# One table for the small inputs, seven buffers for the first modulation weights, output weights loaded during the recurrence, and the expert casts placed anew, in a two-layer hybrid backbone on eight cores

## Chip, cores and metric

The kernel runs on the 8 cores of one Trainium2 chip, the same program on each with its own data: cores 0 to 3 hold four prompt sequences each (1024 tokens a core), cores 4 and 5 one latent sample of 1024 tokens each, and cores 6 and 7 repeat the data of core 0. There is no exchange between cores. The metric is the device time of the slowest core, in microseconds (us).

## The reference

Two trunk layers over tokens of width D = 1024, cut to what matters here:

```python
m = silu(cond) @ w_mod + b_mod             # 6 vectors of 1024 for each layer: "modulation"
h = rmsnorm(x, norm1) * (1 + scale) + shift
# layer 0
u = h @ w_in                               # 1024 x 3584
y_a = b_g * dwconv(c_g * x_a)              # gated short convolution, 512 channels
xc = dwconv(x_b) + lru_conv_b              # 1024 channels, then for 2 directions:
a = exp(-8 * sigmoid(xc @ wa + ba) * softplus(-lam))
hf = scan(a, sqrt(1 - a * a) * sigmoid(xc @ wi + bi) * xc)   # "recurrence"
x = x + gate * (concat(y_a, (hf + hb) * gelu(g)) @ w_out)    # 1536 x 1024
x = x + gate * swiglu(norm(x), w_gate, w_up, w_down)         # hidden width 2816
# layer 1
y_c = attention(...)                       # 8 heads, keys of 128 + 64, 1536 positions
y_d = x0 * irfft(rfft(x1 * v) * rfft(filter))                # "Hyena", 512 channels
x = x + gate * (concat(y_c, y_d) @ w_out)
gates = top2(softmax(norm(x) @ w_router + b_router))         # 8 experts
x = x + gate * sum_e gates[e] * swiglu_e(norm(x))            # hidden width 1408
y = rmsnorm(x, final_norm)
```

All inputs and weights are float32 in DRAM; the matrix products take bfloat16.

## The kernel before

Everything is written by hand: five programs (one for TensorE/PE, ScalarE/ACT, VectorE/DVE, GpSimd/POOL and SyncE/SP) whose instructions run in the order of the code, with semaphores between them (`at` looks up a value to wait for, `sig` names an event, `fence` waits for the end of a stage on other engines). x stays in SBUF. The stages are: norm and input projection, gated convolution (`pA`), recurrence over 8 channel blocks j (`pX`, `pG`, `hd`, `hsum`), output projection (`out_proj(0)`), SwiGLU in two units of 11 blocks (`ffn_unit`), the projections of layer 1, short convolution, Hyena as products with Fourier tables (`Fk`, `Fz`, L746, then the inverse `iF`, L762), attention (8 heads), `out_proj(1)`, router, and the experts in 23 slots.

**Queues.** Loads that change float32 to bfloat16 are issued by POOL and run on its queue (q0, "software_dynamic"); the others are issued by SP on its queue (q1, "hardware_dynamic"). Both move their packets over the same 16 DMA engines. An engine that issues a transfer first waits for its buffer, and everything behind it in that program waits too.

**Ring.** Weights and tables of layer 0 and of the first half of layer 1 go through a ring of six 1 MB buffers in the fixed order of `LOADS`: load i waits until load i-6 has been read (`rfree`). `load` in the POOL program is L1851, in the SP program L2017.

**Casts.** 36 transfers `casts(c0, c1)` (L1869) copy half an expert matrix each (2.9 MB of float32) into a DRAM scratch copy in bfloat16 (1.44 MB). They are on POOL's queue. The experts' slots read the scratch copy much later; the first read waits for cast 35.

**Modulation.** `weigh(n)` (L1307, L1311) on DVE multiplies 2 x 128 rows of `w_mod` by silu(cond) and adds them up in `wac`; four of them and 8 PE column products (`mod_sums`, L486) give one of the 12 vectors. Each needs a 1 MB load into `wsb` (L2034, SP). The first two vectors (n = 0 to 7) are needed before the first projection, since `h` needs shift and scale.

**Gate row g5.** The experts' results are multiplied by the last modulation vector laid out along the free dimension. POOL scales the identity by one column of it (`g5d`, L1964), PE multiplies it with ones (L901), eight times in turns, and ACT copies the row (L1241).

**Router.** `sumsq(3)` (L495) waits for `ecst`, three small loads (router weights `wr`, `kcst`, `upper`) that SP issues once `out_proj(1)` has ended. POOL then scatters the tokens' rows to their slots in DRAM (16 indirect transfers, L1975), SP loads them back (`hrow`, L2105), and the first slot starts (L913).

**Attention's rotary part.** `qr` must be cleared (POOL) and its mask rows and the cosine/sine table `rcs` loaded (SP) before `attn_rope(0)` on DVE (L1661).

## Time and profile before

| | |
|---|---|
| median of 3 runs | 1877.29 us (1876.77 to 1880.37) |
| profiled execution | 1886.98 us, span of its slowest core (core 1) 1885.9 us |
| spans of the 8 cores | 1852.1 to 1885.9 us |
| PE busy on core 1 | 1421.3 us, 75% of the span |
| DVE, ACT, POOL busy | 727.4, 626.9, 241.0 us |
| POOL's queue q0 | 181.70 MB, 55.8% of the 16 DMA engines' span |
| SP's queue q1 | 101.84 MB, 18.3% |
| chain that ended last | PE 61%, issue 10%, DMA 9%, DVE 7%, another core or an unknown queue 5% |

Busy shares are averages over stages that have different limits; a wait counts only where the stage ends with it. MB of a converting transfer are counted as written (bfloat16). "Landing" is the time from the issue of a transfer to its last byte.

### The profile page before, as it was taken

The page shows a single profiled execution, that of the slowest core. Times are in us where ns is not written, and L with a number is a line of the kernel's source. Part 1 is how long each engine was busy: PE and PEld are TensorE (multiplying, and loading weights), DVE is VectorE, ACT ScalarE, POOL GpSimd, SP SyncE. Part 2 cuts the span into 40 slices and gives each one's busy share as a digit, 9 for nine tenths or more (in the row PEclk, how much of TensorE's full clock was granted, in tenths as well). Part 3 has the DMA queues.
Part 4 walks back from the last instruction along what each step waited for, and adds up shares of the span by engine and source line. Part 5 has one row for each costly group of instructions (what it writes and reads, how often), then busy time and mean ns, then how long its engine had stood idle before and what let it go on. Part 6 is the DMA issues. An engine that isn't in the chain of part 4 may idle for free.

```text
span 1885.9 us, 18186 instructions; the slowest of 8 cores (1852.1 to 1885.9 us)
## 1 busy us (share of the span) xinstructions
PE 1421.3 (75%) x6345; PEld 640.2 (34%) x6345; DVE 727.4 (39%) x874; ACT 626.9 (33%) x843; POOL 241.0 (13%) x261
## 2 busy tenths in 40 slices
PE   0477895489999997953429799997372999999890
PEld 0233332233444442431114244433131544444440
DVE  1552898335454553551114144443130112112126
ACT  1312887024101105750000465550180322222222
POOL 0003332200000001100000200000004111111103
PEclk9588997777789897987669899998695999999995
DMA  9669950995786768999994999936916167697507
GB/s 221 184 98 135 118 68 1 180 207 147 161 201 132 174 136 120 131 136 133 137 156 119 119 107 109 143 52 110 180 21 169 38 207 299 219 380 260 209 34 290
DMA packets 136009, 284.71 MB, mean 151 GB/s; under 512 B 21251, under 2 KB 76675, under 8 KB 133104
## 3 DMA queue, kind: packets, MB, share of 16 engines
q0 software_dynamic: 96240, 181.70, 55.8%
q1 hardware_dynamic: 39680, 101.84, 18.3%
q8 instruction: 53, 0.87, 0.2%
q14 instruction: 36, 0.29, 0.1%
HBM read 491.35 MB, written 79.72 MB: 303 GB/s over the span
## 4 chain that ended last, share of the span: by engine, by line
PE 61%; issue 10%; DMA 9%; DVE 7%; another core or an unknown queue 5%; ACT 4%; SPq 3%; POOL 1%; DVEq 0%; ACTq 0%; POOLq 0%
PE ps L507 17%; PE ps L940 10%; PE ps L952 4%; PE ps L598 4%; PE ps L529 4%; DMA wt<-exw_up,ix 4%; PE ps L746 4%; PE ps L642 2%; DMA ring<-l_w_out 2%; PE ps L825 2%; PE ps L827 2%; PE ps L838 2%; SPq L2048 2%; PE ps L840 2%
## 5 line engine op out<-in xcount | busy, mean ns | idle before, releaser
L507 PE MATMUL ps<-h,ring 128*128 128x512 bf16 (+1 forms) x1456 | 369.6, 414 | 34.5 <-DVE ymix L1477 18.5
L940 PE MATMUL ps<-wt,hT 128*128 128x512 bf16 (+1 forms) x1104 | 234.0, 365 | 10.8 <-DMA wt<-exw_up,ix 9.7
L507 PEld LDWEIGHTS ps<-h,ring 128*128 128x128 bf16 (+1 forms) x1456 | 150.2, 104 | 255.5 <-issue 144.3
L1804 DVE TENSOR_TENSOR aexp<-sgm,ps 128x512 bf16<-128x512 f32 (+1 forms) x69 | 44.3, 643 | 274.2 <-PE ps L940 271.3
L940 PEld LDWEIGHTS ps<-wt,hT 128*128 128x128 bf16 x1104 | 106.5, 98 | 117.4 <-issue 18.3
L529 PE MATMUL ps<-ymix,ring 128*128 128x512 bf16 x384 | 94.8, 414 | 51.9 <-DMA ring<-l_w_out 42.4
L1218 ACT ACTIVATE pT<-ps 128x1024 bf16<-128x1024 f32 x96 | 98.4, 1024 | 85.8 <-PE ps L827 85.8
L1311 DVE SCALAR_TENSOR_TENSOR wac<-wsb,siluc,wac 128x1024 f32<-128x1024 f32 x84 | 107.6, 1281 | 42.8 <-DMA wsb<-l_w_mod 37.8
L987 ACT ACTIVATE sq<-x 128x512 bf16<-128x512 f32 x64 | 35.5, 617 | 247.5 <-PE ps L495 97.6
L952 PE MATMUL ps<-wt,aT 128*128 128x512 bf16 x506 | 113.0, 379 | 0.8 <-ACT aT L1249 0.8
L1266 ACT ACTIVATE sgm<-ps 128x512 f32<-128x512 f32 (+1 forms) x69 | 38.8, 562 | 196.8 <-PE ps L940 196.7
L495 PE MATMUL ps<-sq,ones_bf 128*128 128x512 bf16 x64 | 32.3, 554 | 79.8 <-ACT sq L987 51.3
L1043 ACT ACTIVATE sgt<-ps 128x512 f32<-128x512 f32 x44 | 26.2, 597 | 189.4 <-PE ps L507 189.4
L598 PE MATMUL ps<-actt,ring 128*128 128x512 bf16 x352 | 79.9, 390 | 0.0
L746 PE MATMUL ps<-h,ring 128*128 128x512 bf16 x128 | 35.9, 444 | 56.5 <-DMA ring<-Fz 56.4
L825 PE MATMUL ps<-qn,kn 128*128 128x512 bf16 x192 | 73.9, 385 | 5.0 <-ACT pT L1218 2.0
L529 PEld LDWEIGHTS ps<-ymix,ring 128*128 128x128 bf16 x384 | 40.0, 105 | 105.8 <-issue 72.0
L827 PE MATMUL ps<-qr,kr_all 128*128 128x512 bf16 x192 | 73.9, 385 | 0.0
L746 PE MATMUL ps<-ymix,ring 128*128 128x512 bf16 x128 | 35.6, 441 | 44.9 <-DMA ring<-Fk 43.9
L952 PEld LDWEIGHTS ps<-wt,aT 128*128 128x128 bf16 x506 | 49.5, 98 | 58.1 <-issue 1.0
L1417 DVE TENSOR_TENSOR actt<-sgt,ps 128x512 bf16<-128x512 f32 x44 | 30.2, 688 | 97.0 <-PE ps L507 96.9
L1338 DVE TENSOR_TENSOR nt<-x,rstd 128x512 f32<-128x512 f32 x64 | 43.4, 691 | 62.3 <-ACT rstd L992 38.3
(276 smaller groups left out, 1911.8 us busy)
## 6 DMA issues: line engine op xcount, KB each, us to landing
wsb<-l_w_mod SPq DMA_DIRECT2D x48, 1024.0 KB, 9.0
exw_gate<-l_exp_gate POOLq DMA_DIRECT2D x12, 1408.0 KB, 73.7
exw_up<-l_exp_up POOLq DMA_DIRECT2D x12, 1408.0 KB, 101.6
yrows<-ysb SPq DMA_DIRECT2D x23, 512.0 KB
ring<-l_w_in POOLq DMA_DIRECT2D x11, 1024.0 KB, 17.1
exw_down<-l_exp_down POOLq DMA_DIRECT2D x6, 1536.0 KB, 107.0
exw_down<-l_exp_down POOLq DMA_DIRECT2D x6, 1280.0 KB, 119.4
ring<-l_w_out POOLq DMA_DIRECT2D x8, 768.0 KB, 35.9
```

The costliest lines, as they stand in the source:

```text
L507: i = mm(out[0:M, :], v[:, kc, col:col + M], H(kc, hh), start=(kc == 0), stop=(kc == 7))
L529: i = mm(PS[u % 7][:], v[:, kc, o2 * 128:(o2 + 1) * 128], ym[kc][:, HS[hh]], start=(kc == 0), stop=(kc == 11))
L598: i = mm(PS[u % 5][:], v[:, kc, o2 * 128:(o2 + 1) * 128], actt0[kc][:, HS[hh]], start=(kc == 0), stop=(kc == 10))
L746: i = mm(PS[(f % 2) * 4 + 2 * w + part][:], fv[:, c, col:col + 128], SD(part, c) if w == 0 else ZTM(c), start=(c == 0), stop=(c == 7))
L825: mm(PS[2 * pair + hh], kn[hd_ % 2][:, kt * 128:(kt + 1) * 128], qn[hd_ % 2][:, HS[hh]], start=True, stop=False)
L827: i = mm(PS[2 * pair + hh], kr_all[:, kt * 128:(kt + 1) * 128], qr[hd_ % 2][:, HS[hh]], start=False, stop=True)
L940: i = mm(PS[v % 2 * 2 + k][:, 0:w], hT[s % 2][:, kc * 128:(kc + 1) * 128], ex(s, (EXG, EXU)[k] + (kc * 1408 + c0) * 2, w), start=(kc == 0) ...
L952: i = mm(PS[6 + hh], aT[s % 2][:, kc * 128:(kc + 1) * 128], ex(s, EXD + (kc * 1024 + hh * 512) * 2, 512), start=(kc == 0), stop=(kc == 10))
L1218: av_(out=pT[k % 4][:], in_=P2[(kt + max(0, min(4, (kt - 1) // 2))) % 2], func=AF.Exp, scale=SC).then_inc(*sig("pT", (hd_, kt)))
L1311: stt(out=a_[:], in0=w[:, i, :], scalar=siluc[:, kc:kc + 1], op0=ALU.mult, in1=a_[:], op1=ALU.add).then_inc(*sig("wgh", (g, kc)))
L1338: tt_(out=NB[n]["nt"][k % 3][:], in0=X(c, hh), in1=NB[n]["rstd"][hh][:], op=ALU.mult).then_inc(*sig("nt", (n, hh, c), ("end", ("n%d" % n, ...
L1804: tt_(out=at_[s % 2][:, c0:c0 + w], in0=sgm[w_ % 3][:, 0:w], in1=PS[w_ % 2 * 2 + 1][:, 0:w], op=ALU.mult).then_inc(*sig("am", (s, b)))
```

## The change

Six edits, none of which changes the arithmetic:

1. 22 small inputs (conditioning, flags, biases, norms, convolution and router weights) become one table `consts` of 128 x 378 that one transfer loads first; before, 21 transfers loaded them (`cst`, `cnd`), and `wr` came after `out_proj(1)`.
2. `wsb` has seven buffers for the first seven loads of `w_mod` (three again later). SP issues the eight pieces of x, then seven of these loads without a wait. `upper` is loaded then too.
3. The four output weight loads of layer 0 (`wo0`) are issued before the recurrence and in its steps j = 2, 3 and 6, instead of behind it.
4. The casts are placed anew: 0 to 4 as before; 5 to 9 one in each of the steps j = 1 to 5 of the recurrence; 10 to 13 between the ring loads of SwiGLU; 14 to 16 behind the loads of the layer's projections; 17 to 35 behind the loads for attention. Before, 5 to 11 were issued behind the projections' loads, 12 to 21 at stage p1, ahead of Hyena, and 22 to 35 for attention.
5. `qr` is cleared and `rcs` and the masks are loaded at the start of Hyena (they have a place of their own in SBUF now); the p1 mark of SP comes behind three pairs of tables instead of one.
6. g5: POOL writes all eight `g5d` after Hyena, PE multiplies them between the sums of squares and the router's product, ACT's `norm(3)` waits for that, and DVE copies the row. POOL's scatter no longer has the eight turns ahead of it.

The core of the diff (the lists of inputs on the host and the SBUF addresses left out):

```diff
@@ weigh (DVE) and mod_weights (SP)
-            a_, w = wac[g % 2], wsb[n % 3]
-            dve.wait_ge(*at("ws%d" % (n % 3), n))
+            b_ = n if n < 7 else n % 3
+            a_, w = wac[g % 2], wsb[b_]
+            dve.wait_ge(*at("ws%d" % b_, n))
...
-                if n >= 3:
-                    sp.wait_ge(*at("wgh", ((n - 3) // 4, (n - 3) % 4 * 2 + 1)))
+                b_ = n if n < 7 else n % 3
+                if n >= 7:
+                    k = {7: 1, 8: 2, 9: 0}.get(n, n - 3)
+                    sp.wait_ge(*at("wgh", (k // 4, k % 4 * 2 + 1)))
@@ start (SP)
-        d(out=cond[:], in_=cond_d).then_inc(*sig("cnd", 0, by=16))
-        d(out=flags[:], in_=pflag_d).then_inc(*sig("cnd", "all", by=16))
+        d(out=consts[:], in_=consts_d).then_inc(*sig("cst", 0, by=16))
...
-            if c in (1, 3, 5):
-                mod_weights(c // 2, c // 2 + 1)
...
-        for i, (t, src) in enumerate(consts):
-            d(out=t[:], in_=src).then_inc(*sig("cst", i, ("cst", "all"), by=16))
-        mod_weights(3, 12)
+        mod_weights(0, 7)
+        d(out=upper[:], in_=upper_d).then_inc(*sig("ecst", 1, by=16))
+        mod_weights(7, 12)
@@ recurrence (POOL)
+        def out_weights(L, q0, q1):
+            for q in range(q0, q1):
+                load(("wo%d" % L, q), wview(W["l%d_w_out" % L], 0, 12, q * 256, 256), 12, 256)
+
+        out_weights(0, 0, 1)
...
-        for q in range(4):
-            load(("wo0", q), wview(W["l0_w_out"], 0, 12, q * 256, 256), 12, 256)
+            if j in (2, 3, 6):
+                out_weights(0, *{2: (1, 2), 3: (2, 3), 6: (3, 4)}[j])
+            if 1 <= j < 6:
+                casts(4 + j, 5 + j)
@@ ffn (POOL)
+                if b == 1:
+                    casts(10 + 2 * un, 11 + 2 * un)
...
+                if q == 0:
+                    casts(11 + 2 * un, 12 + 2 * un)
@@ layer 1 (POOL)
-        casts(5, 12)
+        casts(14, 15)
         fence(pool, "n2", ("act", "dve"))
         g.memset(kr_all[64:128, :], 0.0).then_inc(*sig("krz", 0))
-        fence(pool, "p1", ("pe", "act", "dve"))
-        casts(12, 17)
-        casts(17, 22)
+        casts(15, 17)
+        fence(pool, "p2", ("pe", "act", "dve"))
+        fence(pool, "p1", ("sp",))
+        for i in range(2):
+            g.memset(qr[i][:], 0.0).then_inc(*sig("qrz", i))
...
-        casts(22, 36)
+        casts(17, 36)
@@ tables (SP)
-        tables(0, 1)
+        tables(0, 3)
         sp.wait_ge(*at("kro", 1))
         sp.wait_ge(*at("krm", "all"))
         sp.h.nop().then_inc(*sig("spe", 1, ("end", ("p1", "sp"))))
-        tables(1, 4)
+        fence(sp, "p2", ("pe", "act", "dve"))
...
+        tables(3, 4)
@@ router (PE)
+            if n == 3:
+                pe.wait_ge(*at("g5d", 7))
+                for c in range(8):
+                    mm(P2[2][:, c * 128:(c + 1) * 128], ones_f[:], g5d[:, c, :], start=True, stop=True).then_inc(
+                        *sig("g5p", c))
...
-        pe.wait_ge(*at("ecst", "all"))
+        pe.wait_ge(*at("ecst", 1))
```

The order of the instructions on three places of the program. First POOL from the end of step j = 1 of the recurrence to the end of step j = 3; `dg` are the diagonals of the convolution, the `TENSOR_TENSOR` is `hsum`, and `exw_` are the casts. Before:

```order
L1917 TENSOR_TENSOR hd_145<-hd_145,hd_143 128x1024
L1896 TENSOR_SCALAR dg_127<-ident,lcw 128x128 x4
L1913 COPY lru_out<-hd_144 128x4
L1913 COPY lru_out<-hd_145 128x4
L1917 TENSOR_TENSOR hd_144<-hd_144,hd_145 128x1024
L1896 TENSOR_SCALAR dg_126<-ident,lcw 128x128 x4
```

and after:

```order
L1916 TENSOR_TENSOR hd_126<-hd_126,hd_124 128x1024
L1862 DMA exw_down<-l_exp_down 128x5x1024
L1889 TENSOR_SCALAR dg_108<-ident,consts 128x128 x4
L1912 COPY lru_out<-hd_125 128x4
L1912 COPY lru_out<-hd_126 128x4
L1916 TENSOR_TENSOR hd_125<-hd_125,hd_126 128x1024
L1840 DMA ring_74<-l_w_out 128x12x256
L1862 DMA exw_gate<-l_exp_gate 128x4x1408
L1889 TENSOR_SCALAR dg_107<-ident,consts 128x128 x4
```

One or two issues stand behind each `hsum` now, ahead of the next diagonals.

Second POOL between the last projection load of layer 1 and the loads for attention. Before:

```order
L1851 DMA ring_91<-l_w_in 128x8x512
L1869 DMA exw_down<-l_exp_down 128x5x1024
L1869 DMA exw_gate<-l_exp_gate 128x4x1408 x2
L1869 DMA exw_up<-l_exp_up 128x4x1408 x2
L1869 DMA exw_down<-l_exp_down 128x6x1024
L1869 DMA exw_down<-l_exp_down 128x5x1024
L1930 MEMSET kr_all 64x1536
L1869 DMA exw_gate<-l_exp_gate 128x4x1408 x2
```

and after (the whole piece, to the first load for attention):

```order
L1840 DMA ring_72<-l_w_in 128x8x512
L1862 DMA exw_up<-l_exp_up 128x4x1408
L1931 MEMSET kr_all 64x1536
L1862 DMA exw_up<-l_exp_up 128x4x1408
L1862 DMA exw_down<-l_exp_down 128x6x1024
L1936 MEMSET qr_236 128x1024
L1936 MEMSET qr_237 128x1024
L1840 DMA ring_73<-l_wq_nope 128x3x1024
```

Of 17 casts at this place three are left; the others went ahead of it or behind the loads for attention.

Third SP at the start of the program, after:

```order
L2023 DMA consts<-consts 128x378
L2039 DMA x<-xT 128x1024 x8
L2035 DMA wsb_155<-l_w_mod 128x2x1024
L2035 DMA wsb_156<-l_w_mod 128x2x1024
L2035 DMA wsb_157<-l_w_mod 128x2x1024
L2035 DMA wsb_160<-l_w_mod 128x2x1024
```

where before a load of `wsb` stood behind every second piece of x, and 19 small transfers ahead of the fourth:

```order
L2034 DMA wsb_176<-l_w_mod 128x2x1024
L2038 DMA x<-xT 128x1024 x2
L2048 DMA conva<-l_conv_a 128x12
L2048 DMA lcw<-l_lru_conv_w 128x32
L2048 DMA lcb<-l_lru_conv_b 128x8
```

The small transfers are gone, and the weights stand behind the whole of x.

## Rows read from the trace of the kernel before

**Rows 1.** Spans of the cores, with the mean granted TensorE clock.

```profile
core 1: 1885.9 us, clock 0.867
```

**Rows 2.** Waits of core 1: us in total, times, longest.

```profile
PE ps L746 <- DMA ring<-Fz: 56.4, 3, 23.3
PE ps L746 <- DMA ring<-Fk: 43.9, 3, 17.7
PE ps L529 <- DMA ring<-l_w_out: 42.4, 3, 33.1
...
DVE at L1661 <- DMA qr<-mk_r: 27.3, 1, 27.3
PE ps L495 <- DMA upper<-upper: 26.7, 1, 26.7
```

**Rows 3.** Timeline of PE in Hyena: start, duration, instructions, idle before.

```profile
835.26 3.61 PE L746 MATMUL ps<-ymix,ring 128*128 128x512 bf16 x16 [1.00 <-ACT h L1173]
...
1005.76 4.48 PE L762 MATMUL ps<-ring,Ys 128*128 128x512 bf16 x20
```

**Rows 4.** DMA queues from 840 to 955 us: packets, MB, share.

```profile
q0 software_dynamic: 4394, 10.92, 82.3%
q1 hardware_dynamic: 4391, 4.42, 18.6%
```

**Rows 5.** The same from 990 to 1008 us, with the casts over.

```profile
q1 hardware_dynamic: 2088, 3.91, 63.2%
```

**Rows 6.** Output weights of layer 1: issue (timeline), and landings, ring 1040 to 1290.

```profile
1048.20 2.08 POOL L1851 DMA_DIRECT2D ring<-l_w_out  x2
...
DMA to landing us min/median/max: 8.6/96.4/184.1
```

**Rows 7.** DMA from 165 to 335 us: busy tenths in 40 slices, and q0.

```profile
DMA  5999959599999999999999700000000000000000
...
q0 software_dynamic: 2896, 7.34, 39.1%
```

**Rows 8.** Timeline of POOL in the recurrence.

```profile
171.04 2.36 POOL L1896 TENSOR_SCALAR dg<-ident,lcw 128x128 f32<-128x128 f32 x4 [4.93 <-PE ps L642]
...
229.31 3.67 POOL L1896 TENSOR_SCALAR dg<-ident,lcw 128x128 f32<-128x128 f32 x4
238.26 1.03 POOL L1913 COPY lru_out<-hd 128x4 f32<-128x4 f32 x1 [5.28 <-DVE hd L1530]
```

**Rows 9.** Output projection of layer 0: timeline, and landings of wsb, 330 to 440.

```profile
348.65 12.30 PE L529 MATMUL ps<-ymix,ring 128*128 128x512 bf16 x48 [33.11 <-DMA ring<-l_w_out]
...
410.63 0.75 DVE L1346 SCALAR_TENSOR_TENSOR x<-ps,mod,x 128x512 f32<-128x512 f32 x1 [2.31 <-PE ps L529]
...
DMA to landing us min/median/max: 11.0/14.1/22.0
```

**Rows 10.** Windows: length, busy of PE, PEld, DVE, ACT, POOL, clock, DMA share, GB/s.

```profile
14.00:49.00 35.00, 4.20 (x8) 0.83 (x8) 7.17 (x6) 7.63 (x12) 0.00 (x0) 1.00 1.07 224
49.00:82.00 33.00, 10.79 (x40) 7.70 (x39) 15.61 (x23) 5.37 (x10) 0.00 (x0) 0.60 0.88 255
...
436.00:535.00 99.00, 98.99 (x377) 42.29 (x378) 49.09 (x56) 19.00 (x29) 5.15 (x5) 0.80 0.57 137
```

**Rows 11.** Timeline of DVE: the last weights before the first projection.

```profile
72.51 2.67 DVE L1311 SCALAR_TENSOR_TENSOR wac<-wsb,siluc,wac 128x1024 f32<-128x1024 f32 x2 [0.99 <-DMA wsb<-l_w_mod]
```

**Rows 12.** Timeline from the end of the output projection to the first expert slot.

```profile
1356.60 4.12 PE L495 MATMUL ps<-sq,ones_bf 128*128 128x512 bf16 x8 [26.66 <-DMA upper<-upper]
...
1403.58 0.23 DVE L1766 SCALAR_TENSOR_TENSOR posi<-rp,rk,rp 128x16 int32<-128x16 f32 x1
...
1413.80 0.46 PE L901 MATMUL ps<-g5d,ones_f 128*128 128x128 f32 x2 [0.92 <-POOL g5d L1964]
...
1423.27 1.11 POOL L1975 DMA_INDIRECT hrows<-h,posi  x1 [0.43 <-issue]
...
1451.85 1.01 PE L913 MATMUL ps<-ident_bf,hrow 128*128 128x128 bf16 x8 [28.10 <-DMA hrow<-hrows]
```

More of the change, by code:

```diff
@@ L337, in program @@
     wac = [m.put(f"wac{i}", [128, 1024]) for i in (1, 0)][::-1]
+    m.cur = wsb0 - 7 * 8192
+    assert m.cur >= nb_end
+    wsb += [m.put(f"wsb{i}", [128, 2, 1024]) for i in range(3, 7)]
     m.cur = base - 12 * 2048
@@ L895, in pe_program @@
             i.then_inc(*sig("xpt", t))
-        pe.wait_ge(*at("g5d", "one"))
-        pair_free(16)
-        for c in range(8):
-            pe.wait_ge(*at("g5d", c))
-            mm(P2[0][:, c * 128:(c + 1) * 128], ones_f[:], g5d[:], start=True, stop=True).then_inc(*sig("g5p", c))
         turn = itertools.count()
@@ L1316, in modulation @@
             dve.wait_ge(*at("modmm", g))
[L1317 removed]
+            dve.wait_ge(*at("cst", 0))
             b0 = 48 if g == 5 else c0
@@ L1686, in dve_program @@
         norm(3)
+        dve.wait_ge(*at("g5p", 7))
+        cp(out=g5row[:], in_=P2[2]).then_inc(*sig("g5e", 0))
         dve.wait_ge(*at("ltr", 0))
@@ L1937, in pool_program @@
         load(("wvv",), wview(W["l1_wv"], 0, 2, 0, 1024), 2, 1024)
-        casts(22, 36)
+        casts(17, 36)
         fence(pool, "p3", ("pe", "act", "dve"))
-        for i in range(2):
-            g.memset(qr[i][:], 0.0).then_inc(*sig("qrz", i))
-        for q in range(4):
-            load(("wo1", q), wview(W["l1_w_out"], 0, 12, q * 256, 256), 12, 256)
+        pool.wait_ge(*at("mod", (1, 0)))
+        for c in range(8):
+            g.tensor_scalar(out=g5d[:, c, :], in0=ident[:], scalar1=mod[1][:, 40 + c:41 + c], scalar2=None,
+                            op0=ALU.mult).then_inc(*sig("g5d", c if c < 7 else "last"))
+        g.memset(ones_f[:], 1.0).then_inc(*sig("g5d", 7))
+        out_weights(1, 0, 4)
         def ew(z, off):
@@ L2294, in prep_inputs @@
         fl[:, 2] = 1.0 - pf
-        m["flags"] = fl
+        table = [cond, fl]
+        for n in ("b_mod", "norm1", "norm2"):
+            table += [one[f"l{L}_{n}"] for L in (0, 1)]
+        table = table[:4] + [table[4], table[6], table[5], table[7]]
+        table += [one[n] for n in ("l0_conv_a", "l0_lru_conv_w", "l0_lru_conv_b", "l0_lru_ba", "l0_lru_bi", "l0_lru_lambda")]
+        table += [h0] + [one[n] for n in ("l1_hy_short_w", "l1_hy_short_b", "l1_hy_bias", "l1_q_norm", "l1_kv_norm",
+                                          "l1_router_b", "l1_router_w")]
+        m["consts"] = np.ascontiguousarray(np.concatenate(table, axis=1))
         maps.append(m)
```

151 lines of the change are left out of this document (57 added, 94 removed).

## Prediction

> **What bounds the kernel now.** I read four views. The spans of the cores come first: core 1 is the slowest [rows 1]. The profiled execution took 1886.98 us, its span 1885.9, so 1.1 us lie around it; it is 9.7 us above the median of 1877.29. I work out the change in stages of this span and take the sum off both. Next the waits [rows 2]: TensorE is busy for 75% of the span, and what it waits for outside its own chains is transfers: the Fourier tables (56.4 + 43.9 us), the output weights of layer 0 (42.4 us) and one small table, `upper`, ahead of the router (26.7 us). Then the timeline of these places, and last the DMA queues, which say why the transfers are late: in Hyena the 16 DMA engines are full with the expert casts, which nobody needs for another 400 us [rows 4]. So much of the time is bound by the order of transfers, not by an engine.
>
> **Hyena, the casts ahead of the tables.** The table products start at 835.26 us and the inverse at 1005.76 [rows 3], 170.5 us apart, for 16 groups of 16 products. One group at full clock takes 3.46 us (3.61 less the overlap of the last), so 55 us of work. From 840 to 955 us q0 moved 4394 packets and q1 4391 [rows 4]: the engines took them in turns. A packet of q0 took 16 x 115 x 0.823 / 4394 = 345 ns, one of q1 (1 KB, a piece of a table row) 16 x 115 x 0.186 / 4391 = 78 ns. A table of 1 MB is 64 packets an engine: 64 x 423 ns = 27 us beside the casts, 5 us without, eight tables 217 against 40 us. That q1 can do this when the casts are over is seen right after: 3.91 MB in 18 us at 63.2% [rows 5]. After the change three casts (14 to 16, 13 us each) are issued at about 700 us and have landed before the first table goes out; six tables are issued before the products start, the last pair needs the buffers of the first and has 29 us to come. I expect 57 us for the stage: **-113 us** (bounds: -60, if the tables need half of today's time for a reason of their own; -115, all but the work).
>
> **The casts have to go somewhere.** A cast costs the engines 39.1% of 170 us over 5.1 casts = 13.0 us in the recurrence [rows 7], and in attention the load issued at 1048.2 behind 14 casts landed 184.1 us later, at 1232.3 [rows 6]; less two loads of 4 to 5 us that is 12.6 us each. Now 19 casts stand there: 1046 + 240 = 1286 on the old scale, then the four output weight loads, the first at 1291, the fourth at 1306. Attention ends at 1286 and TensorE then reads one load per 11 us, so only the first is late: **+6 us** (bounds: 0, and +50 if a cast takes 15.2 us, which is what it took beside the tables, 115 us x 1.44 / 10.92 MB). Attention itself reads nothing from these queues; its rotary table wait of 27.3 us [rows 2] ends while TensorE still projects, so edit 5 is worth 0.
> SwiGLU receives four casts (52 us). The DMA share is 0.57 there [rows 10], no wait of TensorE for the ring stands among [rows 2], and each load is issued some 45 us before its use; the cover of one cast is 13 us, so 0. Without that cover it would be up to 52 us.
>
> **Layer 0: recurrence and output projection.** The DMA engines are idle from slice 23 of 40, that is from 263 us to 335 [rows 7]: 72 us. Into them go five casts (65 us) and four loads (20 us): 13 us too much, in place of the 20 us of loads that stand behind 335 today, and cast 10 follows (13 us). POOL's part: one or two issues of 0.8 to 1.0 us behind each `hsum`, where POOL then idles 5.28 us [rows 8]; hidden, 0. TensorE's wait of 33.11 us falls away and the projection starts at 337 instead of 348.65 [rows 9]. But what comes last next is DVE: it updates x and adds one modulation weight in turns, and their loads are issued at 337. They land after 14.1 us [rows 9] and have three buffers: one per (14.1 + 2.7) / 3 = 5.6 us, the seventh added at 337 + 14 + 6 x 5.6 + 3 = 388. SP issues them behind the small `lru_out` transfer, which now meets busy engines: 0 to 12 us, I take 6. The last update comes at 394 instead of 410.63 [rows 9]: **-16 us** (bounds -28 and -5).
> A rule of the Trainium skill speaks against this edit. The row first: POOL's four diagonals took 2.36 us while DVE was idle and 3.67 us beside it [rows 8], a factor of 1.6; two issues of 1.8 us would become 2.9 us, still under 5.28. By "SBUF — State Buffer", section "SBUF: two separate sides", POOL cannot write its descriptors while VectorE runs in a two-port mode, and a transfer of 620 ns alone took 3100 ns; by that factor of 5 a step with two issues would need 9 us, 3.7 too many in two steps, and the sum would be 7 us worse.
>
> **The start.** From 14 to 49 us the DMA share is 1.07, from 49 to 82 it is 0.88 [rows 10], and DVE adds the last weight at 72.51 [rows 11], each load having waited for one of three buffers. With seven buffers the five weights still missing at 49 come at 255 / 0.88 = 290 GB/s: 5.2 MB in 18 us, with 2 us for the last to land at 69 instead of 72.4. The gone small transfers take work out of the full engines ahead of 49 as well; I give them 1.5 us. **-5 us** (bounds -9, -1).
>
> **The router.** `upper` is there from the start: TensorE's 26.7 us [rows 2, 12] go; `kcst` still comes late but is read 40 us later. The eight g5 products now stand ahead of ScalarE's `norm(3)`: at 0.46 us for one [rows 12] **+4 us**. The scatter starts at 1423.27, behind the eight turns, though its positions are there at 1403.58 [rows 12]; it starts at 1403.9: -19.4. The first slot, at 1451.85, follows it. Its weights: five first expert loads run from 1286 to 1373; shifted by the casts to 1390, they end when the scatter (old scale 1381 to 1401, plus 6) is under way, so no wait. Together **-42 us** (bounds -46, -28).
>
> **The sum** is -5 - 16 - 113 + 6 - 42 = **-170 us**: 1887 becomes 1717 in the frame of the profile, and the median 1877.3 becomes **1707 us**. The slots behind it are untouched.
>
> **The rivals.**
> - *The forecast* (0.60): 1707, its own range 1683 to 1730.
> - *The casts become the bound of attention* (0.14): at 15.2 us each the output weights come 50 us late instead of 6: 1751. For it: 19 casts fill 240 of 240 us, no slack. Against it: 12.6 us was measured at this very place.
> - *Layer 0 gives nothing* (0.12): DVE and the modulation loads pace it as today, with the left-over casts in the way: 1723. For it: the DMA engines are full there before and after.
> - *The change doesn't do what it says in Hyena* (0.06): tables of 1 KB pieces are slow alone too, saving 60 instead of 113: 1760. Against it [rows 5], though those are 2 KB pieces.
> - *POOL is held up by DVE in the recurrence* (0.04). From the rows it costs nothing until an issue takes over 2.6 us (5.28 / 2); at 4.5 us each two steps lose 3.7: 1714. The rule above, from "SBUF — State Buffer", would have it so.
> - *Slower* (0.02): TensorE stays at its lower level of 1.2 GHz in SwiGLU. Core 1 was granted 0.80 from 436 to 535 us, 377 products in 98.99 us [rows 10], 263 ns each against 216 at 2.4 GHz; at the lower level each of the 1056 products costs 216 ns more, 228 us, of which some 20 are lost already: 1707 + 208 = 1915. It decides once over four fifths of SwiGLU run so. Against it: nothing in the edits takes work from TensorE there.
> - The rest (0.02) is a saving above 200 us.
>
> **How the numbers follow.** The range has to leave out 2 in 10. Below, all bounds together (-9 - 28 - 115 + 0 - 46 = -198) give 1679, so 1680. Above, it takes in the forecast, layer 0, POOL and most of the attention case: 1755; out stay the Hyena case, the slower one and the tails. Within 0.2% (3.8 us) is what a measurement of this kernel can't tell from no change; 0.01 for that. Faster 0.97, slower 0.02.
>
> **What the profile after would show.** The first projection near 77 us. TensorE in `out_proj(0)` without a wait for `ring<-l_w_out`, but with DVE waiting for `wsb`, its last update 16 us sooner. Table products in 57 us, with waits for Fk and Fz under 5 us in all, and about 12.6 us a cast in attention, the output projection waiting 0 to 12 us. `sumsq(3)` right behind the last update, the scatter within 1 us of `posi`, and the 67 us from the start of `sumsq(3)` to the first scatter [rows 12] turned into about 51. The forecast is wrong if the tables still wait, or if the casts end well behind attention.

## The result

On the chip of the first measurement the changed kernel takes 0.9237 of the time before, 95% interval 0.9193 to 0.9281: 1729.4 to 1741.3 us against 1876.8 to 1882.2. (Executions in which the four cores of one die ran at a lower clock than the others, one at 1880.8 us among them, are left out here and below.) On the chip of a later run with five rounds the ratio was 0.9166 (0.9141 to 0.9192), 1717.0 to 1729.3 us. Forecast was 1707, a ratio of 0.909: the direction held and the time lies in the stated range, and the gain is 7.6 to 8.3% where 9.1% was expected.

### The profile page after: what moved, and what is told of

It reads as the page before. It is cut to its first block, busy times and chain, and to the rows that moved or that the text cites. A ratio compares the mean times of both kernels' runs of the same rounds, so it can differ in the third digit from the quotient of the medians.

```text
span 1735.7 us, 18027 instructions; the slowest of 8 cores (1673.9 to 1735.7 us)
## 1 busy us (share of the span) xinstructions
PE 1369.3 (79%) x6226; PEld 630.1 (36%) x6345; DVE 729.6 (42%) x875; ACT 625.7 (36%) x842; POOL 245.6 (14%) x261
## 4 chain that ended last, share of the span: by engine, by line
PE 60%; DMA 15%; DVE 7%; ACT 7%; issue 5%; another core or an unknown queue 3%; POOL 2%; SPq 0%; DVEq 0%; ACTq 0%; POOLq 0%
PE ps L500 16%; PE ps L927 11%; DMA wsb<-l_w_mod 5%; PE ps L939 5%; DMA wt<-exw_up,ix 4%; PE ps L522 3%; PE ps L739 3%; PE ps L635 3%; DMA ring<-l_ffn_up 2%; PE ps L818 2%; PE ps L591 2%; PE ps L820 2%; PE ps L831 2%; PE ps L833 2%
## 5 line engine op out<-in xcount | busy, mean ns | idle before, releaser
L500 PE MATMUL ps<-h,ring 128*128 128x512 bf16 (+1 forms) x1422 | 347.2, 397 | 50.4 <-DVE ymix L1463 18.6
L927 PE MATMUL ps<-wt,hT 128*128 128x512 bf16 (+1 forms) x1081 | 233.8, 368 | 16.7 <-DMA wt<-exw_up,ix 14.2
L500 PEld LDWEIGHTS ps<-h,ring 128*128 128x128 bf16 (+1 forms) x1456 | 145.5, 101 | 254.1 <-issue 103.8
L522 PE MATMUL ps<-ymix,ring 128*128 128x512 bf16 x376 | 93.9, 414 | 55.3 <-DMA ring<-l_w_out 33.6
L591 PE MATMUL ps<-actt,ring 128*128 128x512 bf16 x344 | 76.0, 379 | 0.4
L1801 DVE TENSOR_TENSOR ysb<-ps,g5row 128x512 f32<-128x512 f32 x46 | 31.8, 692 | 83.1 <-PE ps L939 83.1
L635 PE MATMUL ps<-U,dg 128*128 128x512 f32 x128 | 60.2, 624 | 4.5 <-ACT av L1077 2.9
L994 ACT ACTIVATE h<-nt,mod,gs 128x512 bf16<-128x512 f32 x64 | 47.1, 801 | 42.9 <-DVE nt L1325 42.1
L473 PE MATMUL ps<-one,wac 128*128 128x1 f32 x192 | 28.5, 278 | 42.0 <-DVE ident_bf L1426 20.1
## 6 DMA issues: line engine op xcount, KB each, us to landing
exw_up<-l_exp_up POOLq DMA_DIRECT2D x12, 1408.0 KB, 78.9
```

Source lines behind the costliest of these rows:

```text
L500: i = mm(out[0:M, :], v[:, kc, col:col + M], H(kc, hh), start=(kc == 0), stop=(kc == 7))
L522: i = mm(PS[u % 7][:], v[:, kc, o2 * 128:(o2 + 1) * 128], ym[kc][:, HS[hh]], start=(kc == 0), stop=(kc == 11))
L591: i = mm(PS[u % 5][:], v[:, kc, o2 * 128:(o2 + 1) * 128], actt0[kc][:, HS[hh]], start=(kc == 0), stop=(kc == 10))
L635: i = mm(PS[7 * j % 4 * 2 + hh], dg[j % 2][:, k, :], U4[:, k + hh * 512:k + (hh + 1) * 512], start=(k == 0), stop=(k == 3))
L927: i = mm(PS[v % 2 * 2 + k][:, 0:w], hT[s % 2][:, kc * 128:(kc + 1) * 128], ex(s, (EXG, EXU)[k] + (kc * 1408 + c0) * 2, w), start=(kc == 0) ...
L994: av_(out=ho, in_=hi, func=AF.Identity, bias=sh, scale=gs[L][k2][:, c:c + 1]).then_inc(*sig("h", (n, hh, c), ("ntfree", (n, hh, c)), ("end ...
```

## The profile after

The spans of the cores in the changed kernel (1736.80 us in this execution), where core 4 and not core 1 of [rows 1] is now the slowest:

```profile
core 1: 1684.1 us, clock 0.927
...
core 4: 1735.7 us, clock 0.917
...
core 7: 1673.9 us, clock 0.930
```

Before, core 4 had a span of 1868.4 us and core 1 one of 1885.9. Core 1 gained 201.8 us and core 4 132.7, so the comparison by stages has to be made core by core, not slowest against slowest. The table gives the lengths of the stages as TensorE's timeline has them (from the first product of one stage to the first of the next, the last one to the end of the span), in us. The 8 cores' mean of before and after is worked out from 8 timelines each, core 4 stands beside it, and the last column is the term of the forecast.

| stage, from .. to | mean before | mean after | difference | core 4 | forecast |
|---|---|---|---|---|---|
| start .. first projection | 80.8 | 77.8 | -3.0 | -1.9 | -5 |
| .. recurrence | 82.1 | 83.1 | +1.0 | -0.3 | 0 |
| .. `out_proj(0)` .. SwiGLU | 254.7 | 245.5 | -9.2 | -10.0 | -16 |
| SwiGLU .. norm | 278.9 | 281.0 | +2.1 | +16.4 | 0 |
| .. projections .. first table product | 111.8 | 112.1 | +0.3 | -2.2 | 0 |
| table products | 171.6 | 55.2 | -116.4 | -115.3 | -113 |
| inverse, values .. attention | 61.4 | 60.5 | -0.9 | -0.7 | 0 |
| attention .. `out_proj(1)` | 218.2 | 234.9 | +16.7 | +23.1 | +6 |
| `out_proj(1)` .. `sumsq(3)` | 72.4 | 44.7 | -27.7 | -28.2 | -26.7 |
| `sumsq(3)` .. first slot | 97.0 | 78.6 | -18.4 | -17.3 | -15.4 |
| slots .. end | 440.3 | 434.1 | -6.2 | +3.6 | 0 |

Three stages carry the gain and one (attention) takes some back. On core 4 SwiGLU takes back a further 16.4 us. Its mean of +2.1 hides two opposite changes: before, cores 0 and 1 needed 298.5 and 297.6 us for it at a mean granted clock of 0.88 to 0.89, and the other six 271.5 to 274.5 at 0.97 to 0.98; after, cores 1, 3 and 7 need 272 and the other five, which now wait for weights, 276.6 to 295.1.

Waits of TensorE on core 4 from 310 to 1290 us, that answer to [rows 2]. The columns are the sum, the times, the longest:

```profile
PE ps L522 <- DMA ring<-l_w_out: 33.6, 1, 33.6
PE ps L900 <- DMA hrow<-hrows: 23.6, 1, 23.6
...
PE ps L500 <- DMA ring<-l_ffn_up: 13.1, 1, 13.1
PE ps L769 <- DMA ring<-l_wv: 12.4, 1, 12.4
```

No wait for Fk, Fz or `upper` is left. The one for `l_w_out` is now that of layer 1, and one for SwiGLU's weights is new. The table products of core 4, which answer to [rows 3]:

```profile
804.85 3.61 PE L739 MATMUL ps<-ymix,ring 128*128 128x512 bf16 x16 [1.05 <-ACT h L1161]
...
860.10 8.15 PE L755 MATMUL ps<-ring,Ys 128*128 128x512 bf16 x36
```

55.25 us apart, all of it work (16 groups at 3.45). The queues of the same core from 750 to 860 us, which answer to [rows 4]: q0 is empty and q1 takes 44.5%.

```profile
q1 hardware_dynamic: 10880, 14.17, 44.5%
...
q0 software_dynamic: 4, 0.01, 0.1%
...
ring<-Fk SPq DMA_DIRECT2D x4, 1024.0 KB, 8.2
ring<-Fz SPq DMA_DIRECT2D x4, 1024.0 KB, 9.1
```

A table of 1 MB lands 8.2 to 9.1 us after its issue (the medians of four Fk and four Fz). Attention: POOL's timeline on core 4 from the value weights to the fourth output weight load (start, duration, instruction, idle before).

```profile
889.15 0.71 POOL L1840 DMA_DIRECT2D ring<-l_wv  x1
...
902.77 1.73 POOL L1862 DMA_DIRECT2D exw_down<-l_exp_down  x2
...
909.23 2.12 POOL L1840 DMA_DIRECT2D ring<-l_w_out  x2
1098.76 1.01 POOL L1840 DMA_DIRECT2D ring<-l_w_out  x1 [187.41 <-PE ps L792]
1158.23 1.01 POOL L1840 DMA_DIRECT2D ring<-l_w_out  x1 [58.46 <-issue]
```

And the landings of its last two casts:

```profile
DMA to landing us min/median/max: 243.8/249.0/254.1
```

The last cast, issued at about 904, lands 254 us later, at 1158. From the landing of the value weights (889.2 + 11) that is 258 us for 19 casts, 13.6 us each. Layer 0 on core 4, first SP's timeline behind the recurrence:

```profile
328.81 0.37 SPq L2046 DMA_DIRECT2D lru_out<-lru_out  x1
342.97 37.67 SPq L2035 DMA_DIRECT2D wsb<-l_w_mod  x8
```

DVE's timeline of the same stretch, which answers to [rows 9]:

```profile
338.52 0.75 DVE L1333 SCALAR_TENSOR_TENSOR x<-ps,mod,x 128x512 f32<-128x512 f32 x1 [4.37 <-PE ps L522]
357.06 0.75 DVE L1294 TENSOR_SCALAR wac<-wsb,siluc 128x1024 f32<-128x1024 f32 x1 [17.79 <-DMA wsb<-l_w_mod]
...
390.76 1.40 DVE L1333 SCALAR_TENSOR_TENSOR x<-ps,mod,x 128x512 f32<-128x512 f32 x2
```

The router, TensorE's timeline first, as in [rows 12]:

```profile
1208.33 0.81 PE L482 MATMUL ps<-sq,ones_bf 128*128 128x512 bf16 x3 [1.22 <-DVE x L1333]
...
1218.12 2.32 PE L488 MATMUL ps<-g5d,ones_f 128*128 128x128 f32 x16
...
1288.39 1.01 PE L900 MATMUL ps<-ident_bf,hrow 128*128 128x128 bf16 x8 [23.63 <-DMA hrow<-hrows]
```

and POOL's, with the first scatter:

```profile
1257.27 1.09 POOL L1975 DMA_INDIRECT hrows<-h,posi  x1 [47.82 <-DVE lE L1765]
```

TensorE no longer waits for weights ahead of `out_proj(0)` (17.4 us are left in which it waits for DVE's last block of the recurrence), but DVE waits 17.8 us for the first modulation weight. It is issued 14 us after `lru_out`. In the router `sumsq(3)` starts 1.2 us behind the last update of x, the g5 products take 2.3 us between sums and router (forecast 4), and the scatter starts 1.2 us after `posi`, which is written at 1256.1: 48.9 us behind the start of `sumsq(3)`, where 51 were forecast.

## The experiments

Each run is compared with the kernel before on the same chip and in the same session. Where it helps, the means of a stage over the 8 cores stand beside it, taken as in the table above. "Changed" is the changed kernel, 0.9237 on one chip and 0.9166 on another, so a ratio alone tells steps under 1% from it only against a run of its own session. Runs 1 to 4 were one session and 5 to 8 another, on the same chip (the kernel before had medians of 1875.2 and 1884.6 us there); 9 to 12 were a third, on another chip. Only the third has the changed kernel in it, so in runs 1 to 8 the stages decide, and not the ratio, except where it lies outside both of the changed kernel's intervals.

**1. The casts back in their old places, all else changed.**

```diff
-            if 1 <= j < 6:
-                casts(4 + j, 5 + j)
...
-        casts(14, 15)
+        casts(5, 12)
...
-        casts(15, 17)
+        casts(12, 22)
...
-        casts(17, 36)
+        casts(22, 36)
```

> The changed kernel with edit 4 alone undone: casts 5 to 11 behind the loads of the projections, 12 to 21 ahead of Hyena, 22 to 35 in attention; three pairs of tables are still issued ahead of the p1 mark. My theory (casts in front of the tables were what made Hyena slow): table products 55 us again become about 170 us, SwiGLU falls back to 272 us on core 4 (288.6 now) and the 33.6 us wait for the output weights of layer 1 goes to 0; 1737 + 115 - 16 - 24 = about 1812 us. Rival (issuing three pairs of tables early did it): the products stay under 90 us and the kernel comes out at 1700 to 1730 us.

Measured: 0.9650 (0.9621 to 0.9678), 1807.0 to 1813.6 us. The table products take 171.8 us again (mean), SwiGLU 273.0, attention 217.1, and layer 0 to SwiGLU 235.8 instead of 245.5. Waits of TensorE on core 4 in Hyena:

```profile
PE ps L739 <- DMA ring<-Fz: 37.3, 2, 21.8
PE ps L739 <- DMA ring<-Fk: 29.2, 2, 18.2
```

Its DMA queues from 795 to 910 us (packets, MB, share):

```profile
q0 software_dynamic: 4413, 10.98, 80.7%
q1 hardware_dynamic: 4415, 4.68, 19.7%
```

That is [rows 4] nearly to the packet. The casts in front of the tables were the cause; three pairs of tables issued early changed nothing. What the new places cost elsewhere is read from the same run: 8.0 us in SwiGLU, 17.8 in attention, 9.7 in layer 0.

**2. The four casts of SwiGLU behind the projections' loads.**

```diff
-                if b == 1:
-                    casts(10 + 2 * un, 11 + 2 * un)
...
-                if q == 0:
-                    casts(11 + 2 * un, 12 + 2 * un)
...
-        casts(14, 15)
+        casts(10, 15)
```

> The four casts of SwiGLU (10 to 13) are issued behind the projections' loads with cast 14. Theory: they made the ring loads late; the waits of 13 to 16 us for l_ffn_up or l_ffn_down (cores 4, 6) vanish and SwiGLU is 272 us on every core; seven casts, 94 us from 694 us on, then end about 785 us, just as the first tables are wanted at 805: Hyena costs 0 to 15 us more. Sum 1721 to 1737 us. Rival (SwiGLU is longer because of TensorE's clock, and the missing load is chance): SwiGLU stays at 272 to 295 us, depending on the core, and the time is 1737 or more.

Measured: 0.9208 (0.9175 to 0.9242), between the two ratios of the changed kernel, so the whole time says nothing here. SwiGLU's mean falls to 273.5 us, its waits for weights are gone on all 8 cores, and the table products rise to 60.2 with waits for Fz of 1.1 to 5.8 us on seven cores. So four casts cost 7.5 us in SwiGLU and seven ahead of Hyena cost 5; six there cost nothing in runs 3, 8 and 10.

**3. Three casts of attention moved ahead of Hyena.**

```diff
-        casts(15, 17)
+        casts(15, 20)
...
-        casts(17, 36)
+        casts(20, 36)
```

> Casts 17 to 19 move from attention to the place ahead of Hyena (15 to 19 there, 20 to 35 in attention). Theory (19 casts at 13.5 us are too many for attention, 16 are not): the casts end 41 us sooner against attention's end, the wait for the output weights of layer 1 falls from 33.6 us to the 10 us that the last head takes, and nothing is lost in Hyena since the engines idle from 780 to 805 us: 1737 - 24 = 1713 us. Rival (the wait is for the issue of the fourth load, which POOL can make only late): it stays above 20 us and the time at 1737. Second rival: tables meet casts, products take 70 us or more, gain under 10 us.

Measured: 0.9065 (0.9021 to 0.9109), 1696.2 to 1706.2 us. Attention is 217.0 us on average (234.9), no core waits for `l_w_out`, and the products stay at 55.2. The output projection on core 4 now starts behind DVE's last head alone:

```profile
1133.24 7.10 PE L522 MATMUL ps<-ymix,ring 128*128 128x512 bf16 x21 [9.45 <-DVE ymix L1660]
```

Both rivals fall. The late issue of the fourth load was no cause: with 16 casts POOL issues it together with the third, and the wait goes because the first has landed.

**4. The first two output weight loads ahead of the last three casts.**

```diff
-        casts(17, 36)
+        casts(17, 33)
...
-        out_weights(1, 0, 4)
+        out_weights(1, 0, 2)
+        casts(33, 36)
+        out_weights(1, 2, 4)
```

> The first two output weight loads of layer 1 are issued ahead of the last three casts instead of behind them; number and place of casts are otherwise the same. Theory (a load waits for all transfers ahead of it in its queue): the first two land about 40 us sooner, TensorE starts the output projection 10 us after attention, and meets the third load, still behind the casts, with a wait of 5 to 10 us in place of 24: 1737 - 15 = 1722 us. Rival: the third load comes as late as the first does now and the wait only moves: 1737 us.

Measured: 0.9167 (0.9106 to 0.9228). Attention's stage is 217.3 us, and TensorE then waits 3.5 to 7.1 us for the next loads, as the theory had it: the stage of the projection grows from 44.7 to 53.4 us. What it had not is that the one behind grows from 78.6 to 84.3: its wait for `hrow` is 25.6 us on average instead of 20.0, and why stays open. Of 17.6 us gained 14.4 are given back. With three casts behind them, the new order of the loads moves the wait; run 3, with three casts fewer, removes it.

**5. The modulation weights do not wait for `lru_out`.**

```diff
-        sp.wait_ge(*at("lrd", 0))
-        sp.h.nop().then_inc(*sig("spe", 0, ("end", ("inB", "sp"))))
-
         fence(sp, "inB", ("pe", "act", "dve", "pool"))
-        mod_weights(12, 20)
+        mod_weights(12, 15)
+        sp.wait_ge(*at("lrd", 0))
+        sp.h.nop().then_inc(*sig("spe", 0, ("end", ("inB", "sp"))))
+
+        mod_weights(15, 20)
```

> SP no longer waits for the landing of the small lru_out transfer before it issues the first three modulation loads behind the recurrence (12 to 14); the wait now stands behind them. Theory (in the changed kernel these loads go out at 343 us on core 4, 14 us behind lru_out, land at 357, and DVE's weights and updates of x follow them): they go out about 10 us sooner and SwiGLU starts 6 to 10 us sooner, at 396 to 400 us on core 4 instead of 405.8: 1737 - 8 = 1729 us. Rival (the loads are as late because the 16 engines are full, and they land in the order in which the bytes move): 0 to 3 us.

Measured: 0.9264 (0.9241 to 0.9286), no faster than the changed kernel. The first weight on core 4 goes out at 336.1 us, 3.9 after `lru_out` instead of 14, and the stages up to SwiGLU are 242.6 us instead of 245.5. But TensorE now waits 4.3 to 9.4 us for an output weight load of layer 0 on six cores, where in the changed kernel none did; on core 4:

```profile
PE ps L522 <- DMA ring<-l_w_out: 6.2, 1, 6.2
```

And SwiGLU's mean is 287.5 (281.0): it waits 5.7 to 23.2 us for its weights, on every core, where in the changed kernel three cores had no such wait. So it looks as if POOL's queue lost what SP's gained, which fits full engines. The rival's 0 to 3 us for layer 0 was right (2.9), and it had not counted what SwiGLU would lose. That loss is only just clear of the spread: the changed kernel's own SwiGLU means, 281.0 and 277.2 on two chips, lie 3.8 apart.

**6. Three buffers for the first modulation weights.**

```diff
-                b_ = n if n < 7 else n % 3
+                b_ = n % 3
...
+            if c in (1, 3, 5):
+                mod_weights(c // 2, c // 2 + 1)
```

> The table of small inputs stays, but the first modulation weights have three buffers again and stand between the pieces of x. Theory (seven buffers brought what the start gained): the first projection starts at 80 to 81 us on most cores instead of 77.7 and the kernel takes 3 us more. Rival (the gone small transfers brought it): it starts at 77 to 78 as in the changed kernel and nothing changes.

Measured: 0.9215 (0.9173 to 0.9257). The first projection starts at 80.1 us on average, against 77.8 and 78.4 in the two runs of the changed kernel and 80.8 before: by this 2 of the 3 us of the start would be the buffers' and 1 the table's. But the other runs with the changed kernel's start have means from 77.3 to 78.9, and the three of this run's own session (5, 7 and 8) 78.8 to 78.9. So 1.2 to 2.3 us are the buffers', and no run tells the table's part from nothing. The whole time can't tell either.

**7. The output weights of layer 0 behind the recurrence.**

```diff
-        out_weights(0, 0, 1)
...
-            if j in (2, 3, 6):
-                out_weights(0, *{2: (1, 2), 3: (2, 3), 6: (3, 4)}[j])
...
+        out_weights(0, 0, 4)
```

> The four output weight loads of layer 0 stand behind the recurrence again; the casts 5 to 9 stay in it. Theory (TensorE's wait there was what held layer 0 up, with DVE's modulation weights close behind): TensorE waits 30 to 35 us again ahead of out_proj(0), the projection's end and SwiGLU's start come 10 to 16 us later, and SwiGLU's first weights come later too: 1737 + 14 = about 1750 us. Rival (DVE and the modulation loads pace layer 0 with or without the wait): SwiGLU starts within 4 us of the changed kernel's 403 to 409 us.

Measured: two executions, 1746.6 and 1752.4 us, where the kernel before had a median of 1884.6: 0.928. Core 4 from 330 to 430 us:

```profile
PE ps L522 <- DMA ring<-l_w_out: 44.3, 2, 35.5
```

The stages up to SwiGLU are 253.9 us, 8.4 more than in the changed kernel and as long as before (254.7), about as the theory had it. Moving the loads is worth that much beside five casts, and 19 us without them (254.7 - 235.8, run 1).

**8. Every cast where the engines were idle.**

```diff
-            if 1 <= j < 6:
+            if 1 <= j < 5:
                 casts(4 + j, 5 + j)
...
-        casts(14, 15)
+        casts(12, 15)
...
-        casts(15, 17)
+        casts(15, 18)
...
+        casts(18, 20)
         load(("wkn",), wview(W["l1_wk_nope"], 0, 2, 0, 1024), 2, 1024)
...
-        casts(17, 36)
+        casts(20, 36)
```

In SwiGLU cast 9 follows the first `fd` load of the first unit, 10 and 11 stand in the second.

> All casts go where the engines were seen idle or where they were covered: 5 to 8 in the recurrence, none in the output projection of layer 0 (9 moves behind its unit's fd load), 9, 10 and 11 in SwiGLU, 12 to 17 ahead of Hyena, 18 and 19 between the query and the key weights, 20 to 35 in attention. Theory (each stage has room for a number of casts of 13.5 us, and what is over shows as a wait): waits for l_w_out 0, for l_ffn under 5 us, for the tables under 4 us, SwiGLU 272 us, layer 0 4 to 8 us shorter: 1700 - 10 = about 1690 us. Rival (three casts more around Hyena cost what the others give back): 1700 us, with waits for Fz of 5 us and key weights late by 5 or more.

Measured: two executions, 1701.2 and 1704.2 us, 0.903: the rival's 1700, and not the 1690 of the theory. Layer 0 up to SwiGLU is 238.0 us (245.5), SwiGLU 276.5, table products 55.2, attention 217.2; but the value weights are late by up to 9 us more (21.4 on core 0, 13.7 on core 4, against 12.4), and the stage ahead of attention is 63.8 instead of 60.5. The rival has this part right: two casts between the query and the key weights make the value weights late. SwiGLU still waits for weights too, up to 6.8 us on five cores.

**9. The changed kernel once more**, the measure for the next three.

> The changed kernel once more, unaltered, on the same chip as the three beside it, in more rounds. Expected 1730 to 1742 us, as before, with waits of 12 to 34 us for l_w_out on all cores. Any theory says the same; it is the measure for the others.

Measured: 0.9166 (0.9141 to 0.9192), 1717.0 to 1729.3 us, where 1730 to 1742 was expected. Attention 240.4 us, SwiGLU 277.2.

**10. Eighteen casts in attention, the last two behind two output weight loads.**

```diff
-        casts(18, 20)
...
-        casts(20, 36)
+        casts(18, 34)
...
-        out_weights(1, 0, 4)
+        out_weights(1, 0, 2)
+        casts(34, 36)
+        out_weights(1, 2, 4)
```

(against experiment 8)

> The casts as in the run with idle places, but none between the query and the key weights; 18 to 35 in attention, the last two of them behind the first two output weight loads. Theory (attention has room for 17 casts of 13.5 us, and the third output weight load is wanted 22 us after the first): no wait for l_w_out above 2 us, key and value weights wait as in the changed kernel (8 to 12.5 us, against 13 to 21 with two casts ahead of them), SwiGLU 272 to 280 us: 1700 - 8 = about 1692 us, ratio about 0.902. Rival (at this point DMA work only moves from one wait to another): 1700 us or more, with waits for l_w_out of 5 to 10 us.

Measured: 0.9042 (0.9008 to 0.9076), 1690.1 to 1702.1 us, which run 3 with 0.9065 (0.9021 to 0.9109) can't be told from, but clearly less than the changed kernel: 0.9865 of the changed kernel on the same chip (0.9042 / 0.9166). Attention 217.3 us, no wait for layer 1's `l_w_out`, SwiGLU 275.7, layer 0 up to SwiGLU 237.7. What is left of the waits for weights is mainly the value weights'; the wait for `hrow` at the first slot is as long as in the changed kernel (23.6):

```profile
PE ps L900 <- DMA hrow<-hrows: 23.9, 1, 23.9
...
PE ps L769 <- DMA ring<-l_wv: 12.0, 1, 12.0
```

**11. SP's tables and rotary table in the old order.**

```diff
-        tables(0, 3)
+        tables(0, 1)
...
+        tables(1, 4)
+        for p in range(4):
+            load(("iF", p), ...)
         fence(sp, "p2", ("pe", "act", "dve"))
         d(out=rcs[0:64, :], in_=ropecos_d).then_inc(*sig("qrm", "c", by=16))
```

> The changed kernel with edit 5's order on SP undone: one pair of tables ahead of the p1 mark, the rest directly behind it, and the rotary table and masks behind the inverse tables. Theory (the tables were slow for the casts alone, and the rotary table's lateness is masked by the projections): table products stay at 55.2 us, attention starts as before, 1737 us. Rival (edit 5 has a part in Hyena's gain or in attention's start): 5 us or more slower, with waits for Fk, Fz or mk_r on TensorE's path.

Measured: 0.9189 (0.9163 to 0.9216) against 0.9166 (0.9141 to 0.9192) of run 9 on the same chip: 4 us more, and the intervals overlap. Products 55.2 us and 60.2 ahead of attention, as in the changed kernel, and no new wait for Fk or Fz on TensorE. SP's part of edit 5 is worth less than this can tell, as forecast; POOL's part, the clearing of `qr`, was not undone.

**12. `upper` late again.**

```diff
-        d(out=upper[:], in_=upper_d).then_inc(*sig("ecst", 1, by=16))
...
-        d(out=kcst[:], in_=kcst_d).then_inc(*sig("ecst", "all", by=16))
+        d(out=kcst[:], in_=kcst_d).then_inc(*sig("ecst", 1, by=16))
+        d(out=upper[:], in_=upper_d).then_inc(*sig("ecst", "all", by=16))
```

> The small table upper is loaded behind the output projection of layer 1 again, behind kcst, and sumsq(3) waits for both; nothing else is changed. Theory (the wait costs what its row says): sumsq(3) starts about 5 us after two small transfers' landings, some 20 to 27 us later than in the changed kernel, and everything behind it moves with it: 1737 + 24 = about 1760 us. Rival (hidden in part: the first expert loads and the scatter's return are late anyway, so that part of it is given back): 1737 to 1750 us, with the wait for hrow at the first slot getting shorter.

Measured: two executions, 1722.8 and 1728.9 us, 0.920 against 0.917 of run 9. The stage up to `sumsq(3)` is 54.0 us instead of 45.1, not 72.4. TensorE's wait on core 2, the slowest:

```profile
PE ps L482 <- DMA upper<-upper: 9.7, 1, 9.7
```

The kernel before on core 1, queue and landings from 1325 to 1360 us:

```profile
q0 software_dynamic: 2549, 6.05, 103.4%
q1 hardware_dynamic: 1328, 0.13, 5.7%
...
wr<-l_router_w SPq DMA_DIRECT2D x1, 32.0 KB, 21.5
upper<-upper SPq DMA_DIRECT2D x1, 32.0 KB, 25.1
```

and this kernel on core 2 from 1186 to 1202 us:

```profile
q0 software_dynamic: 1207, 2.57, 103.7%
q1 hardware_dynamic: 288, 0.10, 4.4%
...
upper<-upper SPq DMA_DIRECT2D x1, 32.0 KB, 9.0
```

Neither theory had it. The engines are as full with the expert weights, but `upper` lands in 9.0 us instead of 25.1. What stood ahead of it before was `wr`, 32 KB in pieces of 8 floats: the queue's 1328 packets become 288. How they can cost so much is worked out as in Hyena, from the engines taking the two queues' packets in turns (an estimate). Before, each of the 16 engines had 1328 / 16 = 83 packets of q1, each behind one of q0 of 16 x 35 x 1.034 / 2549 = 227 ns, with 24 ns for its own: 20.8 us. In this run it is 18 packets at 220 + 39 ns, 4.7 us. The difference, 16.1 us, is that of the two landings. Core 0 of the kernel before bears this out in part. There the engines had a gap while `wr` was under way (two of 40 slices from 1309 to 1328 us at 4 and 3 tenths), and `wr` landed in 6.2 us:

```profile
kcst<-kcst SPq DMA_DIRECT2D x1, 64.0 KB, 8.6
wr<-l_router_w SPq DMA_DIRECT2D x1, 32.0 KB, 6.2
upper<-upper SPq DMA_DIRECT2D x1, 32.0 KB, 17.0
```

But `upper` still took 17.0, which the count of packets does not give. Of the 27.3 us this stage lost (72.4 - 45.1), 8.9 were the price of `upper`'s place and 18.4 what came with `wr`. So putting `wr` into the table `consts` (edit 1) seems to have gained twice what loading `upper` early (edit 2) did; no run put `wr` alone back. The Trainium skill, in "DMA: Bandwidth & Descriptors", section "Why small descriptors are slow (HBM only)", names about 3 cycles of fixed overhead for each packet. In this trace the packets of q1 took 24 ns on average in whole, so 83 of them 2 us of the 20.8. Such an overhead is at most the smaller part here, and the turns with a full queue are the larger.

## Why the prediction held, and where it was off

- **What bounds the kernel.** Right: the order of the transfers. Runs 1 and 3 move nothing but casts, and the kernel takes 1810 and 1700 us.
- **Hyena, -113.** Right: -116.4 on average, and shown by run 1. That a table of 1 KB pieces takes 5 us alone gave a stage of pure work, and it is that: q1's packets took 16 x 110 x 0.445 / 10880 = 72 ns there, 4.6 us for the 64 of a table on one engine. The Hyena rival (tables slow alone) is out.
- **Attention, +6.** The failed term: +16.7 on average and +23.1 on core 4. The mechanism was right (the casts end behind attention and TensorE waits for the first load), the price of a cast, 12.6 us, was too low. It came from core 1 [rows 6], where a cast was cheapest, and was counted from the issue of the load behind the casts. By one reading for all (last landing less that of the value weights, by the number of casts) the kernel before paid 12.9 us on core 1, 13.0 on core 0 and 13.4 to 13.9 on the other six, and the changed one 12.5 (core 7) to 13.6 (cores 4 and 5). With 13.6 the 19 casts take 258 us and not 240, and the wait is the 24 us measured (33.6 less the 9.4 for the last head). The rival of 1751 us had the same mechanism, with 15.2 us a cast too dear; what came lies between it and the forecast. A cast reads 2.88 MB and writes 1.44, so 13.6 us are 318 GB/s. The Trainium skill, in "DMA: Bandwidth & Descriptors", section "Specifications", puts a core's share of the memory at about 358 GB/s, by which 12.1 us (an estimate) is the least. The trace agrees: the 12.5 to 13.9 us measured lie above it.
- **SwiGLU, 0.** A second failed term: the step from "The DMA share is 0.57 there" to "the cover of one cast is 13 us, so 0". The row was one stretch of core 1, whose TensorE was granted 0.80 there [rows 10]. It stands for neither the stage nor the other cores. A little later on core 1 itself, at a clock of 0.87, the share is 0.94, and on core 4 of the kernel before, at full clock from 470 us on, the engines were nearly full (columns as in [rows 10]; core 1, then core 4):

```profile
520.00:570.00 50.00, 50.00 (x222) 23.72 (x221) 26.68 (x29) 2.73 (x4) 4.38 (x5) 0.87 0.94 206
...
418.00:470.00 52.00, 49.79 (x194) 19.46 (x194) 34.09 (x42) 21.06 (x31) 2.11 (x2) 0.87 0.72 167
470.00:520.00 50.00, 50.00 (x244) 24.23 (x243) 31.44 (x35) 8.27 (x13) 3.88 (x4) 1.00 0.93 194
520.00:570.00 50.00, 50.00 (x230) 23.04 (x229) 25.55 (x31) 3.50 (x6) 3.49 (x4) 1.00 1.02 198
```

  That a slower TensorE asks for its weights more slowly fits (from 470 to 520 us the share is 0.60 and 0.71 on cores 0 and 1 at a clock of 0.79, 0.92 and 0.93 on cores 2 and 4 at 1.00), but no run varied the clock. The four casts then cost what comes out of runs 1 and 2: 7.5 to 8 us on average, on single cores up to 23 (core 6, 295.1 us against 272 where nothing waits). Of these 23 us 16.2 are the wait itself; from 510 to 560 us, with the wait in it, the granted clock was 0.83, and in the next 50 us 0.93, where core 7, without a wait, had 1.00.
- **Layer 0, -16.** Off by 7 in the mean: -9.2. The modulation loads follow `lru_out` after 14.2 us on core 4 where it was 4.3 before: 10 more, where I took 6 from a range of 0 to 12. On core 1, whose rows gave the term, the stage did go from 261.7 to 245.4 us, 16.3 less. That is luck in part: that core alone had needed over 256 us before, with a clock of 0.79 in the projection and behind it (0.85 on core 4) that is 0.86 now, which the forecast did not count. Run 1 shows that without casts the move is worth 19 us (254.7 to 235.8), so the casts there cost 10; run 5 brings 3 of that back and has a SwiGLU that is 6.5 longer. The rival in which layer 0 gives nothing is out, though its reason (casts in the way) took half of what the move is worth. That DVE paces the projection once the wait is gone was right. POOL's issues were hidden, and the rival with a POOL held up by DVE did not come: two issues took 1.12 and 0.79 us while DVE worked, and of POOL's idle time of 5.28 us 2.38 are left (POOL's timeline on core 4):

```profile
243.33 1.12 POOL L1840 DMA_DIRECT2D ring<-l_w_out  x1
244.46 0.79 POOL L1862 DMA_DIRECT2D exw_gate<-l_exp_gate  x1
245.28 4.95 POOL L1889 TENSOR_SCALAR dg<-ident,consts 128x128 f32<-128x128 f32 x4
252.61 1.03 POOL L1912 COPY lru_out<-hd 128x4 f32<-128x4 f32 x1 [2.38 <-DVE hd L1516]
```

  By the Trainium skill, "SBUF — State Buffer", section "SBUF: two separate sides", POOL cannot write its descriptors while VectorE runs in a two-port mode, and the prediction's estimate by it was 7 us worse. No issue in the recurrence took over 1.41 us on core 4, and that cost did not come. No row tells in which mode DVE's operations ran at this point, so this says nothing against the rule itself.
- **The start, -5.** -3.0; the buffers bring 1.2 to 2.3, and the table's part isn't told from nothing (run 6).
- **The router, -42.** -46.1. Near in size, but of the wait that [rows 2] put down to `upper` two thirds came with the packets of `wr` ahead of it (run 12). The term stood for both edits together, so its size held though its reason did not.
- **The frame.** The forecast was -170 us, worked out on core 1. The mean of the cores moved by -161, core 1 by -201.8, and the slowest core of the profiled executions by -150, as another core is slowest now. On core 1 SwiGLU alone gave 25.3 us (297.6 to 272.3) where the forecast had 0, since its low clock there is gone; why cores 0 and 1 had it before, no run shows. The cores that now wait for weights are the slowest. On core 4, which set the time, 37 us of the forecast are missing (-132.7): 17 in attention, 16 in SwiGLU, 6 in layer 0, 3 in the start and 4 in the slots, less 9 that the other stages gave beyond it. The measured time lies in the range because the range took in most of the attention case.

## What to carry over

A price of bandwidth is to be read on all cores and not on one, and a DMA share over the whole stage, on cores whose engines run at full speed too: both of the missed terms come from rows of the slowest core. When background transfers are moved out of the way of a stage, each other stage has room for so many of them, and what is over shows up as a wait there. Here that was 6 ahead of Hyena, 16 in attention (18 with the last two behind two output weight loads), and fewer than 7 beside the old ones from the recurrence to the end of SwiGLU: 7 still cost 5 us there (513.4 in run 10 against 508.8 in run 1). A wait named after a small transfer may be that of a scattered one issued ahead of it on the same queue.
